# A hybrid decoder step in fp32: where ScalarE issues the transfers of U, takes the first sines and loads the table for the exponentials

## What was changed

The four transfers of U's group k are issued one after each rounding of the next group, instead of all four behind group k. The two sines move from behind the second chunk of the second QI group (chunk 25) to behind the first chunk of KV (chunk 28). A one-column exponential into `spare` is added behind the last store of the gates.

```diff
-            def steps_out(k):
-
-                act.wait_ge(acc_free[k % 2], k // 2 + 1)
-                for i in range(4):
-                    act.dma_start(W["steps"][k][:, :, :, i, :].rearrange("b h m a -> h m b a"), uq[32 * i:32 * i + 32, k, :, :, :]
-                                  ).then_inc(sem(f"steps_out{k}"), 16)
+            def steps_out(k, i):
+
+                if i == 0:
+                    act.wait_ge(acc_free[k % 2], k // 2 + 1)
+                act.dma_start(W["steps"][k][:, :, :, i, :].rearrange("b h m a -> h m b a"), uq[32 * i:32 * i + 32, k, :, :, :]
+                              ).then_inc(sem(f"steps_out{k}"), 16)
...
                     if g or q:
                         hi(c, q, cols=DI + IH if c == C_KIWI else CW)
+                    if 0 < g < 5:
+                        steps_out(g - 1, q)
                     if q == 1 and g > 2:
                         steps_in(g - 3)
-                    if q == 1 and c == C_QI + 4:
+                    if q == 0 and c == C_KV:
                         act.wait_ge(sem("angles_ready"), 1)
                         act.activation(cos_t[:, :, :], cos_t[:, :, :], ACT.Sin).then_inc(sem("sines_ready"), 1)
                         act.activation(sin_t[:, :, :], sin_t[:, :, :], ACT.Sin).then_inc(sem("sines_ready"), 1)
-                if g < 4:
-                    steps_out(g)
...
             store_gates(0, 7 + N_GATE, 4 * N_GATE - 2)
+            act.activation(spare[:, 0:1], ident[:, 0:1], ACT.Exp)
+
             def prompt_out(i):
```

## The computation

```
h = RMSNorm(x)
proj = h @ w_in          # q, k, v, indexer q / k / weights, the S5 input u, two gates
y_a = sparse_attention(q, k, v, indexer) @ w_attn_proj      # softmax: exponentials
# S5: lam_bar = exp(lam * step), a complex diagonal scan: needs sines and cosines
y_b = glu(gelu(real(C x) + D u) @ w_glu)
x = x + (sigmoid(ga) * y_a + sigmoid(gb) * y_b) @ w_out
x = x + conv_ffn(RMSNorm(x))
return RMSNorm(x)
```

## Baseline

| what | before |
|---|---|
| median of the runs | 1544.87 us |
| profiled execution | 1546.33 us, span 1544.5 us |
| TensorE (PE) busy | 1531.0 us, 99% |
| VectorE / ScalarE / GpSimd busy | 66% / 43% / 30% |
| granted TensorE clock | 0.999 |
| PE's waits over the whole kernel: for `hlo` (start) | 2.2 us |
| for `wlo` (one) | 1.7 us |
| for the identity of GpSimd (start) | 1.6 us |
| for `ps` (one) | 0.8 us |
| for `uq` (one) | 0.4 us |

### One profiled run, no edit

How to read it: one execution, slowest core, us unless ns; L and a number is a source line. 1 busy time by engine, 2 the same in 40 slices (tenths; PEclk the granted TensorE clock), 3 DMA queues, 4 the chain that set the end, 5 groups by cost and what they waited for, 6 DMA issues and landing times.

```text
span 1544.5 us, 33798 instructions
## 1 busy us (share of the span) xinstructions
PE 1531.0 (99%) x12498; PEld 1514.0 (98%) x12498; DVE 1022.7 (66%) x1475; ACT 661.1 (43%) x866; POOL 468.9 (30%) x581
## 2 busy tenths in 40 slices
PE   9999999999999999999999999999999999999998
PEld 8999999999999999999999999999999999999998
DVE  7655788888666666657676767777777764444443
ACT  6334345545566644444333333333333333333332
POOL 8993477877422201221111111111111100001100
PEclk9999999999999999999999999999999999999999
DMA  8877476676766586565555555454545465555552
GB/s 273 235 190 201 134 219 204 193 207 193 236 210 202 156 209 214 163 201 188 163 163 163 164 162 170 156 176 150 179 149 184 147 218 184 175 173 172 171 172 89
DMA packets 298990, 282.16 MB, mean 183 GB/s; under 512 B 35072, under 2 KB 290576, under 8 KB 298768
## 3 DMA queue, kind: packets, MB, share of 16 engines
q1 hardware_dynamic: 283008, 256.69, 54.7%
q10 hardware_dynamic: 13568, 16.62, 3.5%
q0 software_dynamic: 2320, 7.54, 1.5%
HBM read 266.73 MB, written 14.05 MB: 182 GB/s over the span
## 4 chain that ended last, share of the span: by engine, by line
PE 93%; POOL 5%; DMA 1%; issue 1%; ACT 0%; DVE 0%; POOLq 0%; ACTq 0%
PE banks L572 30%; PE banks L574 30%; PE banks L573 30%; POOL angle L1831 1%; POOL sm L1831 1%; POOL angle L1834 1%; PE banks L582 1%; POOL sm L1834 1%; PE banks L700 1%; PE banks L779 0%; PE banks L738 0%; PE banks L715 0%; DMA scratch_z<-zq 0%; POOL rdec L1834 0%; DMA params<-in_s_abs 0%
## 5 line engine op out<-in xcount | busy, mean ns | idle before, releaser
L1274 DVE TENSOR_TENSOR wlo<-raw,whi 128x1024 fp32r<-128x1024 f32 x443 | 557.8, 1273 | 285.7 <-ACT whi L917 281.3
L917 ACT ACTIVATE whi<-raw 128x1024 fp32r<-128x1024 f32 x443 | 462.2, 1052 | 538.8 <-PE banks L574 498.0
L573 PE MATMUL banks<-h_lo,whi 128*128 128x288 f32 x1408 | 415.7, 295 | 0.0
L574 PE MATMUL banks<-h_hi,wlo 128*128 128x288 f32 x1408 | 415.7, 295 | 0.0
L572 PE MATMUL banks<-h_hi,whi 128*128 128x288 f32 x1408 | 414.6, 294 | 0.0
L572 PE MATMUL banks<-hhi,whi 128*128 128x288 f32 (+1 forms) x912 | 271.3, 298 | 4.4 <-DVE hlo L1300 2.2
L574 PE MATMUL banks<-hhi,wlo 128*128 128x288 f32 (+1 forms) x912 | 269.0, 295 | 0.0
L573 PE MATMUL banks<-hlo,whi 128*128 128x288 f32 (+1 forms) x912 | 269.0, 295 | 0.0
L573 PEld LDWEIGHTS banks<-h_lo,whi 128*128 128x128 f32 x1408 | 264.6, 188 | 0.1
L574 PEld LDWEIGHTS banks<-h_hi,wlo 128*128 128x128 f32 x1408 | 264.4, 188 | 0.0
L572 PEld LDWEIGHTS banks<-h_hi,whi 128*128 128x128 f32 x1408 | 264.1, 188 | 0.1
(11 more groups left out here) (339 smaller groups left out, 2165.8 us busy)
## 6 DMA issues: line engine op xcount, KB each, us to landing
raw<-in_w_up SPq DMA_DIRECT2D x352, 256.0 KB, 3.3
raw<-in_w_in SPq DMA_DIRECT2D x223, 256.0 KB, 3.3
raw<-in_w_down SPq DMA_DIRECT2D x176, 256.0 KB, 3.0
raw<-in_w_glu SPq DMA_DIRECT2D x64, 256.0 KB, 3.2
raw<-in_w_out SPq DMA_DIRECT2D x64, 256.0 KB, 3.2
raw<-in_w_attn_proj SPq DMA_DIRECT2D x32, 256.0 KB, 3.9
scratch_gates<-gt ACTq DMA_DIRECT2D x16, 288.0 KB, 3.5
gbt<-scratch_gates POOLq DMA_DIRECT2D x8, 288.0 KB, 3.7
```

Of the source, the lines that this page charges most:

```text
L573: pe.matmul(out, h, xl[:, kt, :], start=False, stop=False)
L574: mm = pe.matmul(out, lo, xh[:, kt, :], start=False, stop=kt == nk - 1)
L917: act.activation(whi[:, s, :, 0:cols], raw[:, s, :, 0:cols], ACT.Copy).then_inc(hi_ready, 1)
L1274: dve.tensor_tensor(wlo[:, s, :, 0:cols], raw[:, s, :, 0:cols], whi[:, s, :, 0:cols], ALU.subtract).then_inc(lo_ready, 1)
```

## Timing with the edit

The kernel needs nearly the same time, 0.16% less.

| | before | after |
|---|---|---|
| median, 22 runs each | 1546.39 us (1544.74 to 1550.12) | 1543.59 us (1543.17 to 1545.58) |
| ratio after / before | | 0.9984, 95% interval 0.9978 to 0.9989 |
| span of the profiled execution | 1544.5 us | 1541.4 us |
| granted TensorE clock | 0.999 | 0.999 |

The ratio says 2.5 us less (0.0016 x 1546.39), between 1.7 and 3.4. The predicted time, 1541.5 us in a range of 1540.7 to 1543.2, was missed. The forecast had given 0.60 to a time lower by over 0.2% and 0.37 to one within 0.2%; the ratio lies within. The kernel before, which had shown 1544.87 in three runs, has its median at 1546.39 over 22: its 22 runs lie up to 5.4 us apart, which is more than the change is worth. The 22 runs of the kernel after lie up to 2.4 us apart.

What follows compares the result with a forecast made beforehand. TensorE, busy 1531.0 of 1544.5 us, was taken as the bound, so only its stops could be won: 2.0 + 0.7 + 0.9 = 3.6 us from 1544.87 gives 1541.3, plus 0.2 allowed makes 1541.5 us, range 1540.7 to 1543.2.

Steps and rivals of the forecast that it cites:

- The failed step: The total: 3.6 us for three stops of TensorE taken from 1544.87 us, giving 1541.3 before an allowance of 0.2.
- new stops: Allowance of 0.2 us for small new stops, which raised the forecast from 1541.3 to 1541.5 us.
- the first term: ScalarE waiting for GpSimd's angles, chunks 26 and 27 unrounded: with the sines three chunks later the whole stop goes, 2.0 us.
- GpSimd to be slowed by 1 to 3 us: At the angles: VectorE, no longer idle, may slow GpSimd by 1 to 3 us, which stays inside three chunks in hand.
- The third term: Exponential's table load, 1.28 us, moves ahead of the wait for the last z tile: probabilities about 1 us earlier, 0.9 counted.
- The second term: Four transfers holding ScalarE 2.56 us ahead of chunk 20: issued singly, the 0.45 us stop goes, 0.7 us with edges.
- The feared loss: Scattered transfers and delayed weight loads run the four-slot ring dry near 90 to 105 us: about 1547 us; slower, chance 0.03.

## Review

### Why the stops were predicted and the time was not

**What the change does, and its main cause.** TensorE was busy in 99% of the span, so the time could fall only where it stood still. In the two profiled executions the same matmuls lie 0.62, 2.01 and 1.03 us closer together across the three stops, 3.66 us in all. The largest part, and the main cause, is the move of the sines, 2.01 us. ScalarE runs its queue in order; before the change it stood 8.23 us at the sines with chunks 26 and 27 unrounded behind it, and TensorE ran dry. In the five traces with the sines there, TensorE resumed 3.65 to 3.67 us after GpSimd had the angles. With two more passes of GpSimd ahead of the angles the kernel before took 1550.58 us, ratio 1.0028, and its stop was 6.40 us instead of 1.73; the kernel after took 1543.78 us with the same two passes, ratio 0.9986, like the change itself (0.9984), and had no stop there.

**The size of the three stops: right for the trace.** The prediction counted 2.0 us for the stop behind the sines, 0.7 for U's last group and 0.9 for the exponentials, 3.6 in all. The traces show 2.01, 0.62 and 1.03. Adding to a recorded idle time the edges around it, the 0.16 us of a matmul's overlap and the slower first matmul, gave the right figures.

**The failed step: 1544.87 minus 3.6.** The stops were read in one execution and taken off a median of others. That profiled execution took 1546.33 us, 1.5 us more than the median of the three timed runs from which the sum was subtracted. From 1546.33 the sum gives 1542.7; the profiled execution after took 1543.17, and the 0.54 us that its start lost makes up the difference. Over 22 runs each the medians are 1546.39 and 1543.59. The forecast of 1541.5 was 2.1 us too low: 1.5 us of it is the low base of three runs, and 0.6 us that the medians fell by 2.8 us where 3.4 (3.6 less 0.2 for new stops) had been counted.

**Why the medians fell by less: the sum left out the start.** The prediction had no term for where TensorE stands when it reaches the first of the three stops. Matched matmul by matmul, the seven other traces (the kernel after and six variants) reach the matmul that stands at 65.9 us in the profiled execution of the kernel before between 0.52 and 1.84 us later. In that execution the matmuls of the start came 0.13 us apart from 6.39 us on; in the profiled execution of the kernel after they came 0.24 us apart until about 10 us. With the early sines such a delay is hidden, because TensorE has to wait for the angles in any case: the stop was 1.73 us in that execution and 1.5, 1.5 and 1.6 us in three others with later starts. With the sines moved nothing hides it, and the 0.54 us stayed to the end. So the stop that the prediction read was the longest of these four. An estimate with the angles and the third stop held as they were in that execution: 3.66 us less the 0.5 to 1.2 us by which six of the seven others were late gives 2.5 to 3.1 us. That fits the medians, but no run isolates the start.

**Why the base moves: the first term was not a constant.** The prediction treated the stop behind the sines as 2.0 us in every run. It ends at GpSimd's angles plus 3.66 us. GpSimd reaches them through some hundred dependent steps in a row, and their length changes between executions of identical work. GpSimd's timeline before, and then after:

```profile
21.54 1.33 POOL L1834 TENSOR_TENSOR sm<-sm,smi 128x32 f32<-128x32 f32 x1
22.95 1.18 POOL L1834 TENSOR_TENSOR sm<-params,sm 128x32 f32<-128x32 f32 x1
```
```profile
20.96 0.25 POOL L1836 TENSOR_TENSOR sm<-sm,smi 128x32 f32<-128x32 f32 x1
21.29 0.25 POOL L1836 TENSOR_TENSOR sm<-params,sm 128x32 f32<-128x32 f32 x1
```

The same two steps took 1.33 and 1.18 us in one execution and 0.25 each in the other. In the first, VectorE worked on tiles of 128 x 1024 and larger from 21.40 on; in the second its next such operation began at 21.91, when they were over. The Trainium skill, "SBUF — State Buffer", section "Who interferes with whom", says that VectorE and GpSimd contend for one port pair and that it is an exclusive lock. The long steps beside VectorE's agree with that; no run here isolates the port.

The small steps alone do not decide when the angles come. One step of 128 x 640 began at 65.43 us in the trace of the kernel before and at 63.12 in that of the whole change with the sines put back, 2.3 us earlier; yet the angles came at 84.12 and 84.40. The large steps in between made that up: one of them took 2.47 us in the first trace and 4.39 in the second.

In the four traces with early sines and without added passes the angles came between 84.12 and 85.06 us, 0.9 us apart. With the sines moved, where VectorE keeps working beside these steps, they came at 82.58 us (80.23 + 2.35) with the whole change and at 86.51 with the sines alone, where the last step took 3.21 us instead of 2.35. The prediction had allowed for GpSimd to be slowed by 1 to 3 us. It was not in the first of these two traces; in the second the angles came 2.4 us later than in the kernel before, and TensorE had no stop there.

On one chip, 32 runs of the kernel before were 4.4 us wide. With the sines moved alone 11 runs were 1.3 us wide, with everything but the sines 11 runs were 3.2 us, and with the whole change and the angles late 10 runs were 0.8 us. So the early sines widen the runs, and that width helped to make three runs a poor base. It is not the only source of width: in the comparison of 22 runs each, those of the kernel before span 5.4 us and those of the kernel after still 2.4. Six of the latter took 1544.9 to 1545.6 us and the other sixteen 1543.2 to 1544.5; only one, of 1543.17, was traced, and what delays the six stays open.

**The third term was not a constant either.** In one trace the exponentials' stop was 0.80 us of idle time, in two others 0.4, and in one it was absent although the table load was still in front. It depends on how soon the last z tile returns from DRAM: the probabilities' matmuls start 6.0 us after its rounding begins, and TensorE wants them 18.0 us after the tile is computed. Returns after 12.95, 12.60, 12.59 and 12.03 us gave a stop of 1.0 us with its edge, 0.6 twice, and none. That the profiled execution had nearly the whole 1.0 us was chance. With the added exponential, which loads the table ahead of the last z tile, the stop was absent in all four traces that had it; in the kernel after, the first exponential starts 14.4 us behind that tile's computation instead of 15.7. The Trainium skill, "ScalarE: Activation LUTs", section "What ACT_TABLE_LOAD costs", gives 1283 ns for the load and about 1380 ns more for a drain at each switch. The trace agrees on the load, 1.28 us, and shows no such drain here: the first exponential starts at 408.34, 1.29 us after the load began at 407.05.

**The second term is real but depends on the first.** The prediction said that four transfers in a row held ScalarE ahead of chunk 20 and so delayed VectorE at U's last group. With the transfers of U issued singly the 0.45 us stop for U's last group went, as forecast. ScalarE stood 1.14 us instead of 2.24 ahead of chunk 20, 1.1 us less, which bears out the "over 1 us earlier" that was forecast. Alone, though, this wins nothing at 88 us, since the stop behind the sines grows by what TensorE gains ahead of it: with the transfers alone TensorE still resumed 3.66 us after the angles. The prediction added the two terms as if each stood by itself. The sum holds only because the sines were moved too.

**The feared loss.** The way to end slower, with the single transfers and later weight loads running the four-slot ring dry near 90 to 105 us, did not happen: the traces after, with and without late angles, name no stop of TensorE there.

**What stays open.** The medians fell by 0.5 us with the sines moved alone and by 0.7 with everything else alone, while the whole gives 2.5 us by its ratio. Taken out of the whole change with late angles (1543.78 us), the sines are worth 1.4 us and the other two parts 1.6. That the parts are worth more together fits a stop which hides what is won or lost ahead of it, but each interval is about 0.0009 wide on either side, 1.4 us, so these runs show which stop each part removes and not how the median divides among them. With late angles in the kernel before, four of nine runs took 1553.8 to 1554.1 us at a mean granted clock of 0.996 to 0.997, the other five 1547.0 to 1550.6 at 0.998 to 0.999; the fall of the clock to 0.50 was seen in the trace of one of the four.

### What to carry to other kernels

When an in-order engine feeds the bottleneck, put a wait for a slow side chain behind as many chunks as the ring holds in hand, and judge the place by the latest arrival seen, not by one trace. A stop that ends at another engine's chain swallows every gain made ahead of it on the bottleneck, so remove it first and don't add up such gains. It also hides a late start, so once it is gone the kernel pays for one. Before subtracting a stop from a median, compare the profiled execution's own time with the median: here they differed by 1.5 us where the whole change was worth 2.5. Three runs are too few for a base when the runs spread by more than the change is worth.

### What the runs showed of the hardware

- A stop of TensorE of 6.40 us was followed by about 5 us at a granted clock of 0.50, with matmuls starting 0.24 us apart instead of 0.13, at a cost of 2.5 us on top. Stops of 1.5 to 1.7 us at the same place left the clock at 1.00.
- Steps of GpSimd on 128 x 32 elements that take 0.25 us in one execution take 1.2 to 1.3 us in another, beside VectorE's large two-input operations. They put one later step of the chain between 63.1 and 65.4 us in the traces. It did not decide when the chain ended: with that step at 65.4 and 63.1 us the end came at 84.1 and 84.4.
- The first matmuls of the kernel ran at the spacing of the half clock, 0.24 us, until about 10 us in one execution and at 0.13 us from 6.39 us on in another.
